# Scores and maximum of a later head moved ahead of the current head's turned tiles, on two engines

### What is the reference?

```python
# 1024 tokens in 8 blocks of 128 queries, 8 query heads of 64, 2 key heads, 256 context keys
s_win = einsum('bnqhgd,bnkhd->bhgnqk', qb, kw) * dh ** -0.5     # 3 * 128 window keys, masked to |q - k| <= 128
s_ctx = einsum('bnqhgd,bchd->bhgnqc', qb, kc) * dh ** -0.5      # 256 context keys
p = softmax(concatenate([s_win, s_ctx, s_sink], -1), -1)
out = einsum('bhgnqk,bnkhd->bnqhgd', p_win, vw) + einsum('bhgnqc,bchd->bnqhgd', p_ctx, vc)
```

### What does the change do?

On TensorE, the scores of head s+2 are issued ahead of the turned tiles of head s, and a wait for the exponential of head s (`a_e`) stands ahead of them, since they overwrite the banks it reads. On VectorE, the maximum of head s+2 is issued ahead of the copy of head s's turned tiles out of bank 4. ScalarE's order stays.

```diff
--- before.py
+++ after.py
@@ -1133,6 +1133,8 @@
                             if isinstance(b, int) and b == 0:
                                 pe.wait_ge(a_k[l], g + 1)
                         q = q_hl[u][g][:, j, :]
+                        if not isinstance(s, int) or s >= 2:
+                            pe.wait_ge(a_e[l], s - 1)
                         if n_win:
                             win, edge = bass.ds(b * P + g * NTOK, WIN), (b > 0) + (b == NX - 1)
                             ends = ps[:, 2 * g, P:512].rearrange("p (t n) -> p t n", t=3)[:, 0:3:2, :]
@@ -1183,11 +1185,11 @@
                         s0 = b * HEADS
                         later = not isinstance(b, int) or b > 0
                         for h in range(HEADS):
-                            turn(s0 + h, h, n_win)
                             if h + 2 < HEADS:
                                 scores(s0 + h + 2, b, u, h + 2, n_win)
                             elif next_win is not None:
                                 scores(s0 + h + 2, b + 1, 1 - u, h + 2 - HEADS, next_win)
+                            turn(s0 + h, h, n_win)
                             if h == 1 and later:
                                 values(b - 1, 3, 0 if isinstance(b, int) and b > NX else WIN)
                             if h == 2 and b > by_dma:
@@ -1777,16 +1779,16 @@
                         s0 = HEADS * b
                         later = not isinstance(b, int) or b > 0
                         for h in range(HEADS):
+                            if h + 2 < HEADS:
+                                head_max(s0 + h + 2, u, h + 2, n_win)
+                            elif next_win is not None:
+                                head_max(s0 + h + 2, 1 - u, h + 2 - HEADS, next_win)
                             dve.wait_ge(a_t[l], s0 + h + 1)
                             n = turned(n_win)[0]
                             dve.tensor_copy(prob_t[h // 2 % 2][h % 2][:, 0:n, :], ps[:, 4, 0:n * P].rearrange("p (n q) -> p n q", n=n))\
                                 .then_inc(a_t_dve[l], 1)
                             if h == 2 and later:
                                 gate_out(b - 1, 1 - u)
-                            if h + 2 < HEADS:
-                                head_max(s0 + h + 2, u, h + 2, n_win)
-                            elif next_win is not None:
-                                head_max(s0 + h + 2, 1 - u, h + 2 - HEADS, next_win)
                             if h == HEADS - 2:
                                 dve.wait_ge(a_nm[l], s0 + HEADS)
                                 dve.tensor_tensor(sink_e[:, u, :], neg_max[:, u, :], sink[:, l, :], ALU.add).then_inc(a_sink[l], 1)
```

### What did one profiled run look like?

One profiled execution on the slowest core, in us unless ns is written; L12 is line 12 of the kernel. 1 busy time (PEld: TensorE's weight loads), 2 busy tenths in 40 slices (PEclk: granted clock), 3 DMA queues, 4 the chain that ended last, 5 costly groups with the idle time before them and its releaser, 6 DMA issues. The chain is left out here.

```text
span 2750.8 us, 38398 instructions
## 1 busy us (share of the span) xinstructions
PE 2613.8 (95%) x15152; PEld 2166.1 (79%) x15152; DVE 1725.0 (63%) x2664; ACT 1056.8 (38%) x2005; POOL 827.2 (30%) x570
## 2 busy tenths in 40 slices
PE   6999999999999999999989989999999999989998
PEld 5789888888866799888888778856687888868886
DVE  4311475677544512775765554958848777699997
ACT  3201223665622401234656334268624222233331
POOL 0000200234631000201326410026213666566664
PEclk9999999999999999999999999999999999999999
DMA  7322322135655413322256431100300444544441
GB/s 279 103 90 71 77 86 68 50 94 194 197 217 180 153 60 83 92 86 59 71 171 194 154 129 48 41 16 1 143 15 27 165 149 150 188 162 136 146 154 68
DMA packets 184321, 314.12 MB, mean 114 GB/s; under 512 B 29282, under 2 KB 110868, under 8 KB 178896
## 3 DMA queue, kind: packets, MB, share of 16 engines
q1 hardware_dynamic: 162416, 296.33, 32.4%
q10 hardware_dynamic: 21728, 15.35, 1.8%
HBM read 235.47 MB, written 70.92 MB: 111 GB/s over the span
## 5 line engine op out<-in xcount | busy, mean ns | idle before, releaser
L1097 PE MATMUL ps<-xn_hi_sb,ft_hi_sb 128*128 128x512 f32 (+1 forms) x720 | 264.3, 367 | 1.8 <-DVE ft_lo_sb L1582 1.8
L1098 PE MATMUL ps<-xn_lo_sb,ft_hi_sb 128*128 128x512 f32 (+1 forms) x720 | 263.3, 366 | 0.0
L1099 PE MATMUL ps<-xn_hi_sb,ft_lo_sb 128*128 128x512 f32 (+1 forms) x720 | 262.9, 365 | 0.0
L1010 PE MATMUL ps<-tm_hi_sb,xn_hi_sb 128*128 128x512 f32 (+2 forms) x576 | 203.0, 352 | 15.2 <-DVE xn_lo_sb L1463 7.1
L1012 PE MATMUL ps<-tm_hi_sb,xn_lo_sb 128*128 128x512 f32 (+2 forms) x576 | 200.8, 349 | 0.0
L1011 PE MATMUL ps<-tm_lo_sb,xn_hi_sb 128*128 128x512 f32 (+2 forms) x576 | 200.4, 348 | 0.0
L1097 PEld LDWEIGHTS ps<-xn_hi_sb,ft_hi_sb 128*128 128x128 f32 x720 | 136.9, 190 | 24.1 <-DVE ft_lo_sb L1582 2.3
L1099 PEld LDWEIGHTS ps<-xn_hi_sb,ft_lo_sb 128*128 128x128 f32 x720 | 136.8, 190 | 21.9
L1098 PEld LDWEIGHTS ps<-xn_lo_sb,ft_hi_sb 128*128 128x128 f32 x720 | 137.1, 190 | 21.5
L2398 POOL TENSOR_TENSOR arena_sb<-arena_sb 128x1024 f32<-128x1024 f32 x10 | 25.7, 2569 | 414.4 <-ACT arena_sb L2113 414.4
L2194 ACT ACTIVATE arena_sb<-ps,neg_max_sb 128x640 f32<-128x640 f32 (+1 forms) x144 | 109.3, 759 | 99.8 <-DVE neg_max_sb L1749 94.0
(11 more groups left out here) (532 smaller groups left out, 7503.7 us busy)
## 6 DMA issues: line engine op xcount, KB each, us to landing
arena_sb<-in_w_ft SPq DMA_DIRECT2D x44, 512.0 KB, 3.5
arena_sb<-mqk_dram SPq DMA_DIRECT2D x36, 512.0 KB, 3.8
hq_dram<-h_part_sb SPq DMA_DIRECT2D x14, 1280.0 KB, 4.9
arena_sb<-x_dram SPq DMA_DIRECT2D x33, 512.0 KB, 7.3
d_raw_sb<-in_w_down SPq DMA_DIRECT2D x16, 1024.0 KB, 5.8
xn_raw_sb<-hq_dram SPq DMA_DIRECT2D x30, 512.0 KB, 3.8
u_raw_sb<-in_w_up SPq DMA_DIRECT2D x16, 768.0 KB, 4.2
xq_raw_sb<-hq_dram SPq DMA_DIRECT2D x23, 512.0 KB, 3.6
```

The source lines that it names most:

```text
L1010: pe.matmul(at, hi, tm_hi[b][:, k, :], start=k == 0, stop=False)
L1097: pe.matmul(to, hi, xn_hi_flat[:, k, at:at + size], start=k == 0, stop=False)
L1098: pe.matmul(to, hi, xn_lo_flat[:, k, at:at + size], start=False, stop=False)
L1099: mm = pe.matmul(to, lo, xn_hi_flat[:, k, at:at + size], start=False, stop=k == KT - 1)
```

### How long did it take before?

| | before |
|---|---|
| time, median of 3 | 2754.55 us |
| profiled execution: its own time | 2752.59 us |
| profiled execution: span in the trace | 2750.8 us |
| mean granted TensorE clock | 0.981 of full |
| busy: TensorE, VectorE, ScalarE, GpSimd | 2613.8, 1725.0, 1056.8, 827.2 us |
| scores, last product of a head (L1144) | 144 times, 487.7 to 1400.1 us |
| row maximum (L1748) | 144 times, mean 776 ns |
| exponential (L2194) | 144 times, mean 759 ns |
| turned tiles (L1154) | 672 products |

### Did it help?

The kernel now needs 0.78% more time.

| | before | after |
|---|---|---|
| time, median of 5 | 2756.58 us (2752.96 to 2759.43) | 2777.24 us (2773.69 to 2783.17) |
| ratio to before | | 1.0078, 95% interval 1.0062 to 1.0093 |
| profiled execution: its own time, span | 2752.59, 2750.8 us | 2781.66, 2779.9 us |
| idle of VectorE ahead of the row maxima | 43.3 us | 105.5 us |
| idle of TensorE ahead of the turned tiles | 13.3 us | 25.8 us |

The kernel is slower by 0.78%, some 21 us. The maxima come earlier for ScalarE, as intended: its wait ahead of the exponentials is nearly gone. But ScalarE isn't less idle for that: nearly the same time, 105.3 us, now stands ahead of its copy of the turned tiles, which come later. TensorE pays for it.

What follows compares the result with a forecast made beforehand. The prediction took TensorE's stream of instructions to bound the windowed attention. A ring of 4.28 us against 3.91 adds 0.37 us to each of 64 pairs, 24 us in all, giving 2778 us, range 2765 to 2788.

Steps and rivals of the forecast that it cites:

- The ring: Windowed attention: from one copy out of bank 4 to the copy two heads on, 4.28 us against 3.91 a pair.
- Nothing to gain by earlier scores: Windowed attention: TensorE is free less than 0.2 us a pair, so earlier scores or maxima at best close that gap.
- The turned tiles were given 0.50 us: Term for TensorE's turned tiles, read from the trace before, 567.06 to 567.56 us: 0.50 us.
- The hand-over from copy to turned tiles: Term for the step from VectorE's copy back to TensorE, estimated like the other hand-over: 0.04 us.
- from the reduce to the copy 1.06 us: Term on VectorE: reduce and scaling until the copy may start, 568.58 to 569.64 us: 1.06 us.
- the copy 0.41 instead of 0.42: Term for VectorE's copy of the turned tiles out of their bank, forecast at 0.42 us.
- The pair before: Windowed attention before the change: one pair of heads repeats every 3.91 us, the base for the added time.
- the forecast 0.37: Windowed attention: added time for each pair of heads, 4.28 us against 3.91, counted over 64 pairs.
- The extra 0.2 us per block feared for the gating product: Each block: the gating product also stands behind VectorE's copy and might add some 0.2 us.
- the high end of the range: Whole kernel: 2788 us, if the gating product adds some 0.2 us to each block.
- The context blocks: Their heads were called short on every side of the ring, and nothing was counted for them.
- The way to the other side: Windowed attention: bank emptied in time, 0.17 us gap gone in 64 pairs, 11 us less, 2744 us; faster by over 0.2%: 0.09.

### Why was the prediction right, and which terms were off?

The prediction said 2778 us, in a range from 2765 to 2788, and slower; measured were 2777.24 us against 2756.58. The forecast was 24 us on top of a median of 2754.55 us (three runs); the measured difference is 20.7 us.

- **The cause, as forecast.** VectorE empties the one PSUM bank (bank 4) into which TensorE turns two tiles of each head's probabilities. Putting the maximum of the head after next ahead of that copy ties the emptying to scores that stand, on TensorE, behind the turned tiles and values products of the head before, and those turned tiles themselves wait for the copy two heads back. This ring, 4.48 us for a pair of heads where the kernel before needs 3.91, is the cause of the slower kernel. Shown by: with TensorE's new order alone 2759.71 us, ratio 1.0009, no loss; with VectorE's new order alone 2902.46 us, ratio 1.0522, with copies 3.04 us apart as summed beforehand; and in the changed kernel with the maximum taken over 256 of the 640 scores, a reduce shorter by 0.40 us, pairs shorter by the same 0.40 us and the whole loss gone (ratio 0.9993).
- **Nothing to gain by earlier scores, as forecast.** The step was that TensorE has no free time that earlier scores could fill; it was busy 39.64 of 40.00 us in the windowed attention before. ScalarE's waits for the maximum did shrink, from 99.8 to 16.2 us over the whole kernel, and bought nothing: ScalarE wasn't the bound, and its idle time ahead of its copy of the turned tiles rose from 3.1 to 105.3 us.
- **The ring was summed too short: 4.28 us, measured 4.48.** Two terms were too small. The turned tiles were given 0.50 us, their length when scores follow; now the products of probabilities and values follow and the step takes 0.70, with a gap of 0.17 where the width of the weights changes. The hand-over from copy to turned tiles, estimated at 0.04, was 0.12. One term was too large: from the reduce to the copy 1.06 us, read off a place where another small VectorE instruction stood between, was 0.99, and the copy 0.41 instead of 0.42. Together 0.20 + 0.08 - 0.07 - 0.01 = 0.20 us.
- **The pair before was taken too short: 3.91 us, on average 4.01 in its trace.** 3.91 is the undisturbed pair; with the work at the ends of blocks the 60 inner pairs took 120.98 + 119.78 = 240.76 us, 4.01 each. After the change they took 267.48 us, 4.46 each, as that work now falls into the ring's idle time. The growth per pair is therefore 0.45 us, between the forecast 0.37 and the 0.57 that the ring's length alone would give. The extra 0.2 us per block feared for the gating product (a VectorE product that also stands behind the copy) didn't appear: the pairs stay at 4.48 us. Nor does that term give the high end of the range: 16 blocks x 0.2 = 3 us makes 2781 and not 2788 us.
- **The context blocks (queries with the 256 context keys alone) were counted as nothing.** Their pairs went from 2.09 to about 2.49 us. In the trace the first layer's last maximum is 13.8 us later than before, and the second layer's first 12.7 us: 1.1 us came back in between.
- **The near hit is in part luck.** The ring's true 4.48 us against the forecast's own 3.91 would have given 64 x 0.57 = 36 us and some 2791 us, outside the range. The ring summed 0.20 us too short and the pair before taken 0.10 us too short worked against each other.
- **The way to the other side did not open.** This rival held that the ring would not close, that the gap of 0.17 us in each pair would vanish, and that the kernel would be 11 us faster. The ring closed, and the gap is no wait for scores: with TensorE's new order alone it is still there, behind the values products.
- **A second ring lay close by, and no sum had it.** With the values products moved ahead of the turned tiles in the changed kernel, VectorE's ring was gone and the time stayed at 2776.29 us (ratio 1.0081): TensorE's added wait for the exponential and ScalarE's copy of the turned tiles, which stands ahead of the next exponential, close a ring of 4.27 us.

What stays open: attention grew by 27.2 us in the traces and the medians by 20.7 (by the interval 17 to 26). The profiled execution of before was faster than any of the timed ones (2752.59 us against 2752.96 to 2759.43), that of the changed kernel among its slowest (2781.66 of 2773.69 to 2783.17). Part of the spread may lie in attention itself: with TensorE's new order alone attention is 9.1 us longer in its trace than in that of before, while its median is only 1.5 us higher. So the growth of 0.45 us a pair is that of one trace against one trace, and 20.7 us over 64 pairs would be 0.32; how the difference divides wasn't measured.

The gap at a change of width agrees with what the Trainium skill says under "TensorEngine Tiling (Array Packing)", Key Properties: "Changing tiling mode (not just tile) drains the TensorE". The 0.17 us is this trace's number. And the Trainium skill's "Perfetto Trace Analysis", Optimization Strategy, holds that a gap which repeats through a stretch on the engine that should be saturated can mean too few buffers in PSUM; this trace agrees as far as the wait goes, with weight loads idle for 0.50 us in each pair ahead of the turned tiles into the one bank 4; a second bank for them wasn't tried.

### What carries over to other kernels?

Before moving an instruction ahead of another on an engine with idle time, write down every ring through the new order (each engine's order, each buffer that must be emptied) and sum it by the trace: the longest ring or the busiest engine's stream sets the pace, and an engine that is idle in every round can still be a link. If a consumer's copy frees a buffer with no spare, let nothing stand ahead of it that needs later work of the producer. Count a round with its neighbours as they will stand in the new order, and compare with the average round of before, not with its best.

### What did the runs show of the hardware?

- A change of TensorE between weights of 128 and of 64 columns costs about 0.17 us each time, with no wait for any engine: with the values products cut in two, two more changes a pair took the stream from 3.91 to 4.26 us. Cutting a group of narrow products to shorten a dependency was no gain here (2781.24 us).
- TensorE's granted clock was lower in one slower order. With VectorE's order alone TensorE was busy 4.14 of 6.07 us in five pairs in a row, at a clock of 1.00 of full, and in the sixth the mean clock was 0.76: 7.26 us for the same 40 products. An estimate of a slower order by its waits alone leaves that out. In the changed kernel, busy 37.01 of 40.00 us, the clock was 1.00 from 520 to 560 us.
- The busy time of TensorE hides a slower pace: from 400 to 361 products in 40 us (10% fewer) its busy time went only from 39.64 to 37.01 us (7% less), and the weight loads from 33.79 to 30.69 us (9% less). The spacing of a repeated instruction told more than either.
